# Decode sums of two state space layers: GpSimd adds the halves of its products, and does the skip products

## What was changed

GpSimd's `read_state(i)` does two more things after its product: it waits for it, and adds the upper 64 columns of each sequence to the lower 64, in place (`folded`). At the first step of each group it also does the skip product of that group's decode columns (`skip`, semaphore `skipped`), between the product and the addition. VectorE's `sum_y` waits for `folded` instead of `h_read` and reduces 64 columns for each sequence; `gate` no longer does the skip product but waits for `skipped`. Two more semaphores are needed, so the attention layer gives ten of its own back between its two blocks (`retire`).

```diff
+    def retire(self, *names):
+
+        for name in names:
+            c = self.owned.pop(name)
+            self.spare[c.step, c.soft].append(c)
...
-    tmp_read = count("tmp_read")
+    tmp_read, skipped, folded = count("tmp_read"), count("skipped"), count("folded")
...
                     nc.gpsimd.tensor_tensor(tmp[:, i % 2], hbuf[:, i % HB], cg[:, g % 2], ALU.mult).then_inc(*h_read.one())
+                    if i % 4 == 0:
+                        skip(g)
+                    pool.wait_ge(*h_read.at(i + 1))
+                    nc.gpsimd.tensor_tensor(tmp[:, i % 2, :, 0:64], tmp[:, i % 2, :, 0:64], tmp[:, i % 2, :, 64:128], ALU.add).then_inc(*folded.one())
+
+                def skip(g):
+
+                    a = slice(4 * g, 4 * g + 4)
+                    gain = par("m_d", j * CI + 4 * g, 4).rearrange("p (c o) -> p c o", o=1).to_broadcast([128, 4, NB])
+                    nc.gpsimd.tensor_tensor(xbc[:, a, LP:T], xbc[:, a, LP:T], gain, ALU.mult).then_inc(*skipped.one())
...
-                    dve.wait_ge(*h_read.at(i + 1))
-                    nc.vector.tensor_reduce(ys[:, i], tmp[:, i % 2], AX.X, ALU.add).then_inc(*tmp_read.one())
+                    dve.wait_ge(*folded.at(i + 1))
+                    nc.vector.tensor_reduce(ys[:, i], tmp[:, i % 2, :, 0:64], AX.X, ALU.add).then_inc(*tmp_read.one())
...
-                    skip = par("m_d", j * CI + 4 * g, 4).rearrange("p (c o) -> p c o", o=1).to_broadcast([128, 4, NB])
-                    nc.vector.tensor_tensor(xbc[:, a, LP:T], xbc[:, a, LP:T], skip, ALU.mult).then_inc(*y_summed.one())
-                    dve.wait_ge(*y_summed.now())
+                    dve.wait_ge(*skipped.at(g + 1))
                     nc.vector.tensor_tensor(xbc[:, a, LP:T], xbc[:, a, LP:T], ys[:, a], ALU.add).then_inc(*y_linked.one())
...
+        core.retire("squared", "rooted", "root_inv", "root_spread", "normed", "tables_made", "tables_kept", "pe_folded", "scores_made", "hidden")
```

## What the kernel has to compute

```python
states = jnp.einsum('bcsgn,bcsgh,bcsghp->bcghpn', bc, decay_end, xdt)
...
def step(h, inp):
    cd, st = inp
    return cd[..., None, None] * h + st, h
...
y_off = jnp.einsum('bclgn,bclgh,bcghpn->bclghp', cc, jnp.exp(acum), h_prev.swapaxes(0, 1))
...
y = y + xs * d_skip.astype(F32)[:, None]
y = y.reshape(bsz, L, M_DINNER).astype(u.dtype)
y = rmsnorm(y * jax.nn.silu(z), norm_g)
return y @ w_out, new_buf, h.astype(h0.dtype)
```

## Baseline

| what | value |
|---|---|
| median of 3 runs | 2023.08 us (2019.1 to 2023.89) |
| span of the profiled execution, first to last instruction (no other time of it is given) | 2026.7 us |
| TensorE busy | 1943.7 us, 96% |
| VectorE busy | 840.2 us, 41% |
| ScalarE busy | 596.6 us, 29% |
| GpSimd busy | 119.8 us, 6% |
| mean granted clock of TensorE | 0.975 |
| products of states with C on GpSimd (L656) | 32, mean 2358 ns |
| reduces of them on VectorE (L1077) | 32, median 1214 ns |

### One profiled run, no edit

One profiled execution on the slowest core, in us unless ns is written; L12 is line 12 of the kernel. 1 busy time (PEld: TensorE's weight loads), 2 busy tenths in 40 slices (PEclk: granted clock), 3 DMA queues, 4 the chain that ended last, 5 costly groups with the idle time before them and its releaser, 6 DMA issues. The chain is left out here.

```text
span 2026.7 us, 29609 instructions
## 1 busy us (share of the span) xinstructions
PE 1943.7 (96%) x10863; PEld 1238.7 (61%) x10863; DVE 840.2 (41%) x2036; ACT 596.6 (29%) x1353; POOL 119.8 (6%) x100
## 2 busy tenths in 40 slices
PE   9989999999999888999999999999989989999998
PEld 7877764444778556744445888644437877764443
DVE  4698243332212448242332263333314699243322
ACT  3487121112112217311112433211114587121111
POOL 0233000000100000000000000000000233000000
PEclk8989999999999769999999999999999989999999
DMA  9888589999837883499999474799998788489998
GB/s 324 255 283 260 156 331 421 421 421 402 278 114 251 285 267 146 175 415 421 422 421 343 155 229 148 287 421 421 421 413 247 244 276 263 152 336 421 421 421 328
DMA packets 243125, 629.07 MB, mean 310 GB/s; under 512 B 14185, under 2 KB 169113, under 8 KB 193353
## 3 DMA queue, kind: packets, MB, share of 16 engines
q1 hardware_dynamic: 231176, 613.88, 81.1%
q0 software_dynamic: 2368, 8.48, 1.3%
q10 hardware_dynamic: 9472, 5.28, 0.9%
HBM read 600.39 MB, written 35.56 MB: 314 GB/s over the span
## 5 line engine op out<-in xcount | busy, mean ns | idle before, releaser
L1652 PE MATMUL bank<-ring,e_xg 128*64 128x512 f32 x1536 | 338.4, 595 | 3.9 <-DMA ring<-in_moe_w 3.9
L713 PE MATMUL bank<-uT,ring 128*128 128x264 f32 x1280 | 299.6, 393 | 0.0
L713 PEld LDWEIGHTS bank<-uT,ring 128*128 128x128 f32 x1280 | 244.7, 193 | 48.8 <-issue 7.6
L1652 PEld LDWEIGHTS bank<-ring,e_xg 128*64 128x64 f32 x1536 | 108.4, 137 | 215.8 <-issue 207.1
L1680 PE MATMUL bank<-e_late,e_hT 128*64 128x512 f32 x1024 | 229.4, 596 | 4.6 <-ACT e_hT L1803 2.7
L1535 DVE TENSOR_TENSOR xT<-xT,bank 128x264 f32<-128x264 f32 x256 | 109.9, 429 | 180.8 <-PE bank L1707 177.2
L1529 DVE TENSOR_TENSOR e_hg<-e_sg,bank 128x512 f32<-128x512 f32 x32 | 22.0, 688 | 384.2 <-PE bank L1652 384.2
L1799 ACT ACT_TABLE_LOAD x32 | 41.1, 1283 | 438.6 <-PE bank L1652 438.6
L1680 PEld LDWEIGHTS bank<-e_late,e_hT 128*64 128x64 f32 x1024 | 69.7, 136 | 141.6 <-issue 119.7
L1652 PE MATMUL bank<-e_late,e_xg 128*64 128x512 f32 x512 | 115.9, 594 | 11.7 <-DMA e_late<-in_moe_w 11.6
L1707 PE MATMUL bank<-e_from_row,e_yg 128*128 128x264 f32 x512 | 124.0, 396 | 3.1 <-issue 3.1
(11 more groups left out here) (533 smaller groups left out, 2299.4 us busy)
## 6 DMA issues: line engine op xcount, KB each, us to landing
ring<-in_moe_w SPq DMA_DIRECT2D x192, 1024.0 KB, 15.7
e_late<-in_moe_w SPq DMA_DIRECT2D x192, 1024.0 KB, 18.7
ring<-in_m_w_in SPq DMA_DIRECT2D x40, 1024.0 KB, 9.2
s_hbuf<-in_ssm SPq DMA_DIRECT2D x32, 512.0 KB, 6.3
out_ssm_s<-s_hbuf SPq DMA_DIRECT2D x32, 512.0 KB, 4.0
ring<-in_m_w_out SPq DMA_DIRECT2D x16, 1024.0 KB, 7.3
ring<-in_h_w_in SPq DMA_DIRECT2D x16, 1024.0 KB, 6.9
n_page<-in_cache_cmp SPq DMA_DIRECT2D x48, 256.0 KB, 4.7
```

The costliest lines, as they stand in the source:

```text
L713: mm = nc.tensor.matmul(bank[p % 3][:, 0:T], W.view(s, KT, 256)[:, k, c:c + 128], uT[:, k], start=(k == 0), stop=(k == KT - 1))
L1652: mm = nc.tensor.matmul(bank[b][CAP * j:CAP * j + CAP, :], xg[:, EK // 2 * h + k, CAP * j:CAP * j + CAP], rows_of(key)[:, k], start=(h + k ...
```

## On the chip

New time over old: 1.0034, so close to no change.

Ten runs of each kernel on the same chips: 2029.72 us after (median, 2021.67 to 2034.31) against 2020.97 before. The ratio is 1.0034, with an interval of 1.0018 to 1.0049: slower by 6.9 us (3.6 to 9.9); the medians alone are 8.8 us apart. The span of the profiled execution is 2029.6 us, where that of before is 2026.7. Lines of the state space layer have moved: L1069 is L1085, L1077 is L1093, L1096 is L1112, L1115 is L1131, L1131 and L1134 of `gate` are L1145 and L1148, L656 is L662, L797 is L813, L713 is L729, L810 is L826; the additions are L666, the skip products L672. In the text a "batch" is the eight updates of one state by VectorE, the "tail" is the time from `rows(3)` to the first wait of the output projection.

What follows compares the result with a forecast made beforehand. TensorE, 96% busy, waits 16.3 us for VectorE or ScalarE; GpSimd's work holds VectorE's two-operand SBUF instructions. 2.6 + 1.1 + 1.0 = 4.7 us a layer, 9.4 for two: span 2036.1, median 2032.5 us (+0.46%), range 2026 to 2040.

Steps and rivals of the forecast that it cites:

- The sums: VectorE's reduces: halving saves 0.53 us each, 8.5 us a layer; only those ahead of `rows(2)` or in the tail count.
- The fold: GpSimd's addition of upper to lower columns behind each product: 1.2 us, with bounds of 0.55 and 2.36.
- The chain to `rows(2)`: VectorE's work up to `rows(2)`, delayed by additions and held updates: `rows(2)` at 147.6 instead of 144.99, +2.6 us.
- The batches of 4.6 us among the signs: Sign in the profile after: updates of states 7 and 9 take about 4.6 us, with one update held twice.
- The rival of the kept port: VectorE keeps GpSimd out through each batch: +2.2 us up to `rows(2)`, 2.7 a layer, 2028.5 us; chance 0.24.
- `rows(0)` unmoved: Sign in layer 0: `rows(0)` stays at 120.1, since `attend(0)` is held by the product of state 5 anyway.
- `out(0)`: Sign in layer 0: the output projection's first wait ends near 213.5, where it ended at 209.53 before.
- Between: Between 147 and 200 in layer 0: VectorE's idle time takes up the delays, no new wait of TensorE.
- The tail: From `rows(3)` to the output projection's first wait: another 0.5 to 1.4 us late, 1.1 taken.
- the 0.5 that I had put on the last fold: End of the tail: addition 15 behind its product, less the savings of the halved sum and L1129: +0.5 us.
- the 0.6 for the addition of state 14: Tail, at `gate(2)`: addition 14 asked for just before L1134, +1.2 us if first; part of the 1.1 taken.
- The clock: Behind the output projection's wait, grown to about 3.5 us: lower clock costs up to 2.9 us a layer, 1.0 taken.

Runs made afterwards that it cites:

- memset_for_fold: The changed kernel with two GpSimd writes of zeros over the upper halves in place of each addition; ratio 0.9984 to the kernel before.
- fold_twice: The changed kernel with each addition made twice, one after the other; ratio 1.0138 to the kernel before.
- fold_early: The changed kernel with additions and halved reduces only for states 0 to 5, the other ten reduced whole; ratio 0.9990 to the kernel before.
- skip_only: The kernel before with the skip products alone moved to GpSimd, all 1024 columns reduced on VectorE; ratio 0.9989 to the kernel before.
- half_no_fold: The changed kernel without the addition, VectorE reducing the lower halves only, right behind the product; ratio 0.9957 to the kernel before.
- fold_only: The changed kernel with the skip products back on VectorE in `gate`; ratio 1.0046 to the kernel before.
- order_before: The kernel before with VectorE's order changed: `attend(0)` ahead of step 5, `gate` ahead of the unit's steps; ratio 0.9978 to the kernel before.

## Review

### Why the prediction was right, point by point

Forecast +0.46%, 9.4 us; measured +0.34%, 6.9 us; the range 2026 to 2040 holds 2029.7 (the chip's kernel before was 2 us faster in these runs). That the number came so close is in part luck: of the 9.4 us the pair of traces shows 3.7, as the points below and the sum at their end say. The mechanism is shown: it goes with the reading of SBUF (memset_for_fold), grows with the number of additions (fold_twice), is absent from the convolution stage (fold_early) and has nothing to do with the skip products (skip_only).

- *The sums.* 0.68 us a row, as forecast. That two of the four savings ahead of `rows(2)` are lost to the product's hold is shown by half_no_fold: 1.09 us against 1.06.
- *The fold.* 1.27 us a row; I took 1.2 (the estimate of 1.12 lies lower still). But inside a batch it costs less than its row: batch 7 ends 1.09 us later, counted from `rows(0)` (123.49 + 5.00 - 0.08 - 118.59 = 9.82 against 8.73), batch 9 grows by 1.0 where I had put 1.4 for fold and skip product. The chain to `rows(2)` was mis-sized by this: 1.95 us, not 2.6. The batches of 4.6 us among the signs don't fit the prediction's own steps, which give 5.1 and 5.4 (a batch begins 0.53 us sooner behind the halved sum and waits as much longer for the product); they are 5.00 and 4.93. The steps between were right in kind: `weigh(2)` +0.55 (0.67), `attend(2)` ends +1.47 (1.65), `take_rows(1)` starts +1.95 (2.57).
- *The rival of the kept port.* Its +2.2 us doesn't come out of the prediction's own constants: if fold 8 runs behind batch 9, the sum of state 8 has to wait for it, and L1115 starts some 2.7 us later, as late as in the forecast. So the chain couldn't have told the two apart; the held update (125.48, 1.43 us) does, and it speaks for the forecast.
- *`rows(0)` unmoved.* Yes, 2.74 us of wait; fold 5 went behind `attend(0)`.
- *`out(0)`.* I wrote 213.5. Counted from `rows(0)` the wait ends 90.60 us after it (209.19 - 118.59), which would be 210.7 in the times of the trace before: 1.2 us later than before, not 4. It is made up of +1.95 for the chain, -1.3 for the clock behind `rows(2)` and +0.5 for the tail.
- *Between.* No new wait of TensorE between `rows(2)` and the output projection; VectorE's idle time at the two `weigh` was left at 0.84 and 1.98 us in layer 0.
- *The tail.* The step that failed. I let the addition come ahead of L1134; in all three gates of each layer that come behind a product L1148 went first, and the addition (153.42, 193.25), or the skip product (173.25), waited. From `rows(3)` to the wait for the gain it takes 0.5 and 0.3 us longer in the two layers, instead of 1.1: the 0.5 that I had put on the last fold is there, the 0.6 for the addition of state 14 is not. With the skip product back on VectorE the addition does come first (fold_only), and the kernel is about 0.1% slower still, within the intervals.
- *The clock.* I took +1.0 us a layer. Compared with 10.5 us from `rows(2)` to `rows(3)` at full clock (order_before), before lost 2.9 us in both layers and after 1.6; behind the wait for the gain, after lost 1.6 us in layer 0 and nothing in layer 3. So the clock took 1.0 us less in this pair of traces, not 2 more. In the traces of skip_only and fold_early one layer loses 1.6 and the other 3.0 behind the same wait of 2.85 us: one trace doesn't settle such a term. I had also let the length of the wait decide ("below about 2.4" the clock stays): ahead of the output projection of fold_early a wait of 2.12 us cost 1.6 us in layer 3, and one of 2.11 us nothing in layer 0.

The two layers are longer by 2.75 and 0.96 us in the pair of traces, 3.7 together, of which 2 x 1.95 is the chain, 0.8 the tail and -1.0 the clock. The timed runs say 6.9, at least 3.6. The pair of traces isn't typical of them: the trace after is of an execution 1.7 us above its median (2031.38), and if the time exceeds the span by 1.8 us in both, that before is of one of about 2028.5 us, an estimate that lies above all ten timed executions of that kernel. Outside the stretches from `rows(0)` to the routing of the two layers the traces of before and skip_only, whose wait at `rows(0)` is the same, take 1731.5 and 1723.4 us: 8 us where nothing of weight differs. So 3.7 may be too little for the usual execution; which place holds the rest stays open.

### What to carry to other kernels

Before work is given to GpSimd, look at what VectorE does in the microseconds behind the signal that starts it: in these traces an instruction of VectorE with two operands in SBUF waits until GpSimd's product or addition has ended (5.00 us for a batch of 2.19), a reduce or one that reads PSUM does not (four of L1131 take 1.11 us beside them or alone), and a share of busy time (6% here) says nothing of this. Halving a reduce is worth nothing where the next instruction is held anyway. The order of VectorE's own work (with the skip products moved, which alone made no difference that shows) was worth twice what the split lost, 0.74% against 0.34%: put PSUM work and reduces behind each signal to GpSimd, and two-operand work ahead of it; then look where the wait has gone.

### What I had not expected of the hardware

- Eight back-to-back updates don't keep GpSimd out, which the forecast had: its addition came among them in the batches of states 7 and 9 of layer 0 (5.00 and 4.93 us instead of 3.91 without it). What it hadn't is that this costs VectorE 1.0 to 1.1 us for a row of 1.27.
- A GpSimd instruction can itself be held long: the skip product of 32 columns at 173.25 took 1.26 us instead of 0.25, with L1148 (171.05) waiting ahead of it and taking 3.36.
- Behind waits of the same length (2.85 us) TensorE lost 1.6 us or 2.9 to 3.0 to the lower clock, behind 2.11 and 2.12 us (fold_early) nothing and 1.6, behind 1.92 us (half_no_fold) 0.2 at most.
